# Hybrid layer with a mixture of experts: one staging buffer less for the expert weights, and another order of the splits

## The chip, the cores and the metric

One core of a Trainium2 chip runs the whole layer. The metric is the device time of one execution in microseconds, the median of three runs. The engines are named as the profile names them: PE (TensorE), DVE (VectorE), ACT (ScalarE), POOL (GpSimd) and SP (SyncE, which here only issues transfers).

## The reference, cut to what matters

The layer mixes 2048 latent tokens of width 1024 (a recurrence, windowed attention, an output projection) and then sends each token to 2 of 32 experts. The change touches the second half:

```python
def hier_moe(xf, wg, bg, we, be, w1, w3, w2):
    ...
    def run_block(args):
        xblk, e = args
        h = jax.nn.silu(xblk @ w1[e]) * (xblk @ w3[e])
        return h @ w2[e]
    yb = lax.map(run_block, (xb, blk_e)).reshape(n_blocks * MOE_BLK, D)
    y_assign = yb[dest] * gate.reshape(-1)[order][:, None]
    return jax.ops.segment_sum(y_assign, tok_sorted, num_segments=T)
...
x = layer_norm(ALPHA * x + g2 * y.reshape(B, S, D), ln2_g[l], ln2_b[l])
```

Every expert has w1 and w3 (1024x512 each) and w2 (512x1024), in f32.

## The kernel before

**Stages.** The kernel is a row of blocks, one after the other: modulation, projection, recurrence, attention, output, routing, experts, combine (the last LayerNorm). A block begins when all engines have left the one before it.

**Memory.** One tensor, `arena`, holds nearly all working data, and each stage lays it out anew; in some stages the weights lie at its end (`WIN0`, `GATE0`). In the expert stage (`expert_memory`) it holds the split weights of two lanes (`w`), the staging area `st`, and the activations. Before the change these fill its 51712 columns exactly.

**Lanes and steps.** The token units (64 tokens each) are sorted by expert. Lane 0 works through the first half of the units and lane 1 through the second, one unit of each lane per step; 40 steps here. An expert's weights stay in the lane's `w` while its units last. `starts(eng, n)` reads from a table whether a lane is *fresh* at step n, that is, whether it begins a new expert, and how many experts each lane has begun (`own`) or both together (`both`). All engines branch on it with `If`.

**Weights.** Each of the three matrices is 2 pieces of 128x2048 f32 (1 MB). A piece is loaded by SP into the staging area, ACT rounds it to f16 into `whi` (L2048), and DVE writes the remainder as f16 into `wlo` (L2121, helper `low`). PE multiplies with three f16 products (L2200 to L2202). The staging area has 5 pairs of slots: w1 of lane 0, w1 of lane 1, w3 of lane 0, w3 of lane 1, and one pair that both lanes share for w2. A load of a piece waits until DVE has finished with the piece that was in the slot before (`weights`, wait at L1969). SP issues in one fixed order: w2 of step n-1 (lane 0, lane 1), then w1 of step n+1 (both lanes), then w3 of step n+1, and so on; a load that must wait holds all later ones. Five pairs of the first step are loaded during routing.

**Order on each engine in step n** (indices in brackets are the step that the data belongs to):

- PE: up1(n), transposes of y (n-2) (L2257), up3(n), transposes of x (n+1) (L2212), down(n-1). up1 waits for `x_low(n)`, up3 for `h_low(n-1)`, down(n-1) for `h_low(n-1)` and for `scale_y(n-2)`. The transposes of y wait for `keep_y`.
- ACT: `keep_y(n-2)` (L2071), w2 of n-1, w1 of lane 0 (n+1), `silu(n)` (L2060), w1 of lane 1, `x_high(n+1)` (L2055), w3 of lane 0, w3 of lane 1, `h_high(n)` (L2065).
- DVE: w2 of n-1, `scale_y(n-2)` (L2154), w1 of lane 0 and lane 1 (n+1), `hidden(n)` (L2141, needs both lanes of up3(n)), `x_low(n+1)` (L2121, 1024 columns), w3 of lane 0 and lane 1, `h_low(n)` (L2121, 512 columns).
- POOL gathers the tokens of later steps and adds finished rows into DRAM.

A weight split of lane 0 overwrites what PE has just used, so ACT waits for the count of the first lane (`up1_mm`), which PE raises half way through up1.

**The rows of the last LayerNorm** (`combine_ln2`) lie in the staging area; SP loads them when the last w1 split is done (L1984 to L1990), and the combine stage waits for them.

## Time and profile before

| | |
|---|---|
| median of 3 runs | 2077.54 us (2074.08, 2077.54, 2081.28) |
| the profiled execution | 2081.28 us, its span 2079.5 us |
| PE / DVE / ACT / POOL busy | 82% / 70% / 51% / 25% of the span |
| mean granted TensorE clock | 0.923 |
| expert stage | about 1140 to 2001 us of the span |
| weight pieces loaded in it | 192 of 1 MB (32 experts, 6 pieces each) |
| HBM read / written | 343.38 MB / 68.19 MB |

Times in rows of the timeline are microseconds from the start of the span; a row with [x <-engine line] had its engine idle for x before it, until the instruction named.

### The profile page before, as it was taken

To read this page: it belongs to the slowest core of one execution; us is meant where nothing else is said; L and a number is where in the kernel's file an instruction comes from. 1 tells how busy PE (TensorE), PEld (TensorE's weight loads), DVE (VectorE), ACT (ScalarE), POOL (GpSimd) and SP (SyncE) were. 2 spreads that over 40 slices of the span, in tenths; PEclk is the share of its full clock that TensorE was granted. 3 is DMA by queue.
4 is the path that set the end of the run, shared out by engine and by line. 5 is a ranking of instruction groups with operands and counts; after the bars stand their busy time and mean duration, and the time that the engine had idled before them with its cause. 6 is when DMAs were issued, how large, how long until landed. Compare 5 with 4: busy or idle time off the path is not lost. (4 is left out here: it accounts for less than half of the span.)

```text
span 2079.5 us, 76106 instructions
## 1 busy us (share of the span) xinstructions
PE 1713.2 (82%) x31174; PEld 1373.2 (66%) x31176; DVE 1464.5 (70%) x1828; ACT 1066.5 (51%) x1378; POOL 526.5 (25%) x413
## 2 busy tenths in 40 slices
PE   3488888888669997899961689986899799999947
PEld 0266666434257776455541689986899799999932
DVE  2466766388869997788878747777888636578727
ACT  2234343577558886433311535566676435456626
POOL 0000000000047777333322113231323121233213
PEclk7599999999889999899975899998999899999979
DMA  9321211367363331344326576898999748879837
GB/s 375 104 92 56 96 60 52 129 229 259 122 251 124 115 121 40 125 153 159 136 91 223 196 242 206 266 361 316 352 373 342 263 137 280 270 228 368 272 77 278
DMA packets 167293, 412.59 MB, mean 198 GB/s; under 512 B 15977, under 2 KB 24625, under 8 KB 165553
## 3 DMA queue, kind: packets, MB, share of 16 engines
q1 hardware_dynamic: 155554, 369.14, 49.4%
q0 software_dynamic: 11664, 42.47, 8.3%
q8 instruction: 44, 0.72, 0.1%
q14 instruction: 31, 0.25, 0.0%
HBM read 343.38 MB, written 68.19 MB: 198 GB/s over the span
## 5 line engine op out<-in xcount | busy, mean ns | idle before, releaser
L2200 PE MATMUL ps<-arena 128*128 128x64 f16 x7680 | 708.5, 195 | 53.9 <-DVE arena L2121 25.7
L2200 PEld LDWEIGHTS ps<-arena 128*128 128x128 f16 x7680 | 686.5, 99 | 62.5 <-issue 50.4
L2201 PE MATMUL ps<-arena 128*128 128x64 f16 x7680 | 708.3, 195 | 4.7 <-issue 3.9
L2202 PE MATMUL ps<-arena 128*128 128x64 f16 x7680 | 708.2, 195 | 3.9 <-issue 3.0
L2201 PEld LDWEIGHTS ps<-arena 128*128 128x128 f16 x7680 | 686.2, 99 | 6.0 <-issue 5.0
L2202 PEld LDWEIGHTS ps<-arena 128*128 128x128 f16 x7680 | 686.3, 99 | 2.8 <-issue 2.7
L2121 DVE SCALAR_TENSOR_TENSOR arena<-arena 128x2048 f16<-128x2048 f32 (+1 forms) x232 | 457.6, 2012 | 162.9 <-ACT arena L2048 95.5
L2048 ACT ACTIVATE arena<-arena 128x2048 f16<-128x2048 f32 x192 | 359.0, 1904 | 126.3 <-DMA arena<-w 80.0
L644 PE MATMUL ps<-arena 128*128 128x256 f16 (+1 forms) x1680 | 237.7, 303 | 21.1 <-DVE arena L529 21.1
L644 PEld LDWEIGHTS ps<-arena 128*128 128x128 f16 x1680 | 165.8, 100 | 87.3 <-DVE arena L529 15.2
L2015 POOL COPY ix<-gidx 128x1 int32 (+1 forms) x40 | 47.0, 1176 | 531.3 <-DVE arena L2154 531.3
L1161 DVE CUSTOM_DVE_ANT_0 arena<-ps,arena,small 128x640 f32<-128x640 f32 x128 | 112.8, 881 | 16.5 <-issue 7.0
L2055 ACT ACTIVATE arena<-ps 128x1024 f16<-128x1024 f32 x41 | 41.8, 1020 | 156.2 <-PE ps L2212 156.2
L1103 PE MATMUL ps<-arena 128*128 (+3 forms) x768 | 94.3, 260 | 28.9 <-DMA arena<-qT_d 28.2
L1115 PE MATMUL ps<-idn,arena 128*128 128x128 f32 x640 | 93.9, 278 | 20.8 <-DVE arena L1167 9.7
L1203 ACT ACTIVATE arena<-ps 128x640 f16<-128x640 f32 x128 | 90.1, 704 | 37.7 <-PE ps L1134 31.2
L1194 ACT ACTIVATE arena<-arena,small 128x640 f32<-128x640 f32 x128 | 105.0, 820 | 6.3 <-DVE small L1161 6.3
L1167 DVE SCALAR_TENSOR_TENSOR arena<-ps,arena 128x640 f16<-128x640 f32 x128 | 104.8, 819 | 3.6 <-ACT arena L1203 3.6
L2019 POOL DMA_INDIRECT x_d<-arena,ix x40 | 94.9, 2374 | 33.8 <-POOL ix L2015 32.0
L1115 PEld LDWEIGHTS ps<-idn,arena 128*128 128x128 f32 x640 | 68.8, 141 | 47.9 <-issue 28.2
L910 PE MATMUL ps<-arena 128*128 128x512 f16 x384 | 88.4, 385 | 12.1 <-DMA arena<-hT_d 11.8
L1571 PE MATMUL ps<-arena 128*128 128x512 f16 x256 | 97.9, 382 | 0.0
(308 smaller groups left out, 3107.6 us busy)
## 6 DMA issues: line engine op xcount, KB each, us to landing
arena<-w SPq DMA_DIRECT2D x192, 1024.0 KB, 12.0
arena<-hT_d SPq DMA_DIRECT2D x64, 512.0 KB, 6.2
arena<-w_mod SPq DMA_DIRECT2D x16, 1536.0 KB, 8.3
h_d<-arena SPq DMA_DIRECT2D x17, 512.0 KB, 3.0
x_d<-arena SPq DMA_DIRECT2D x17, 512.0 KB, 2.6
arena<-x SPq DMA_DIRECT2D x8, 1024.0 KB, 6.2
hT_d<-arena SPq DMA_DIRECT2D x16, 512.0 KB, 3.1
arena<-x SPq DMA_DIRECT2D x16, 512.0 KB, 4.7
```

Source lines behind the costliest of these rows:

```text
L644: mm = pe.matmul(o, lhs, rhs, start=first and n == 0, stop=last and n == 2)
L1115: mm = pe.transpose(pT(m)[:, q * P:(q + 1) * P], b[f"s{m % 4}"][:, q * P:(q + 1) * P], idn[:])
L1161: nc.vector.tensor_tensor_reduce(b[f"s{m % 4}"], scores_at(m), b[f"mask{j}"], -undo, neg_sink[:, h:h + 1], ALU.add, ALU.min, nm[j][:, h:h ...
L1167: nc.vector.scalar_tensor_tensor(b[f"plo{m % 2}"].bitcast(F16), pT(m), P_SCALE, b[f"phi{m % 2}"].bitcast(F16), ALU.mult, ALU.subtract).the ...
L1194: nc.scalar.activation(b[f"s{m % 4}"], b[f"s{m % 4}"], ACT.Exp, bias=nm[j][:, h:h + 1], scale=-1.0, accum_out=den[j][:, h:h + 1]).then_inc ...
L1571: pe.matmul(o, lhs_hi, whi[:, k, cols], start=(at == 0), stop=False)
L2019: pool.indirect_dma_start(g["x1_d"], bass.IndirectOffsetOnAxis(ix[:, 1:2], 0), b["y0"], None, compute_op=ALU.add)\
L2048: nc.scalar.activation(whi[lane][:, cols], b["st"][:, slot * PIECE:(slot + 1) * PIECE], ACT.Copy, scale=W_SCALE)\
L2121: return nc.vector.scalar_tensor_tensor(dst, src, scale, high, ALU.mult, ALU.subtract)
L2200: pe.matmul(out, whi[lane][:, at:at + P], high, start=first, stop=False)
L2201: pe.matmul(out, whi[lane][:, at:at + P], low, start=False, stop=False)
L2202: return pe.matmul(out, wlo[lane][:, at:at + P], high, start=False, stop=last)
```

## The change

The staging area goes from 5 pairs of slots to 4: w3 of the two lanes now shares one pair, as w2 does. With it:

- `stage_slot`, `landed`, `hi`, `lo` and `of_lane` treat w3 like w2; loads and splits of w3 count by `both`.
- SP no longer loads w3 of lane 1 during routing; it is the first weight load of the expert stage (`weights(second, 1, 1, 1)`).
- ACT splits w3 of lane 0 before `x_high(n+1)`, once PE has finished the first lane of up3(n); w3 of lane 1 stays behind `x_high`.
- DVE splits w1 of lane 0 ahead of `scale_y(n-2)`, and w3 of lane 0 ahead of `hidden(n)`; w3 of lane 1 stays behind `x_low`. In the prologue w3 of lane 0 stands ahead of `x_low(0)`.
- The LayerNorm rows get 2048 columns of their own and are loaded at the start of the expert stage; the wait and the loads at its end go.
- The arena shrinks from 51712 to 50500 columns, which moves `WIN0` and `GATE0`.

```diff
-ARENA = 51712
-WIN0 = ARENA - KD * D_IN
+WIN0 = 50500 - KD * D_IN
...
 def stage_slot(kind, lane, p):
-    return (2 * kind + lane) * PER + p if kind < 2 else 4 * PER + p
+    return lane * PER + p if kind == 0 else (kind + 1) * PER + p
...
-            for e, kind, lane in ((e0, 0, 0), (e1, 0, 1), (e0, 1, 0), (e1, 1, 1), (e0, 2, 0)):
+            for e, kind, lane in ((e0, 0, 0), (e1, 0, 1), (e0, 1, 0), (e0, 2, 0)):
...
-        return pair[kind][lane] if kind < 2 else pair[2]
+        return pair[0][lane] if kind == 0 else pair[kind]
...
             sp.dma_start(b["g2"], g["mod_rows"][0:1, 5 * D:6 * D].to_broadcast([P, D])).then_inc(g2_ld, 16)
+            for row, dst in enumerate(combine_ln2(arena).values()):
+                sp.dma_start(dst, g["ln2"][row:row + 1, :].to_broadcast([P, D])).then_inc(sem("h_ld"), 16)
...
             second = table(sp, TAB_E1, 0, NE - 1)
+            weights(second, 1, 1, 1)
             for_step(1, (0, 1))
             weights(second, 2, 1, 1)
             for_step(2, (0, 1))
@@
             for_step(step_count(sp, 1), (2,))
-            turns = starts(sp, steps)[1]
-            sp.wait_ge(lo[0][0][0], lo[0][0][1] + PER * turns[0])
-            sp.sem_inc(g["alone"], 1)
-            for row, dst in enumerate(combine_ln2(arena).values()):
-                sp.dma_start(dst, g["ln2"][row:row + 1, :].to_broadcast([P, D])).then_inc(sem("h_ld"), 16)
@@ ACT
                 silu(n)
                 with act.If(fresh[1] == 1):
                     split(0, 1, own[1])
+                with act.If(fresh[0] == 1):
+                    act.wait_ge(up3_mm, START + 2 * n + 1)
+                    split(1, 0, both[0])
                 x_high(n + 1)
-                for lane in range(2):
-                    with act.If(fresh[lane] == 1):
-                        split(1, lane, own[lane])
+                with act.If(fresh[1] == 1):
+                    split(1, 1, both[1])
                 h_high(n)
             for lane in range(2):
                 split(0, lane, 0)
+            split(1, 0, 0)
             x_high(0)
-            split(1, 0, 0)
-            split(1, 1, 0)
+            split(1, 1, 1)
@@ DVE
+                fresh, own, both = starts(dve, n + 1)
+                with dve.If(fresh[0] == 1):
+                    split(0, 0, own[0])
                 if at_least(n, 2):
                     scale_y(n - 2)
-                fresh, own, both = starts(dve, n + 1)
-                for lane in range(2):
-                    with dve.If(fresh[lane] == 1):
-                        split(0, lane, own[lane])
+                with dve.If(fresh[1] == 1):
+                    split(0, 1, own[1])
+                with dve.If(fresh[0] == 1):
+                    split(1, 0, both[0])
                 hidden(n)
                 x_low(n + 1)
-                for lane in range(2):
-                    with dve.If(fresh[lane] == 1):
-                        split(1, lane, own[lane])
+                with dve.If(fresh[1] == 1):
+                    split(1, 1, both[1])
                 h_low(n)
             dve.wait_ge(g2_ld, START + 16)
             for lane in range(2):
                 split(0, lane, 0)
+            split(1, 0, 0)
             x_low(0)
-            split(1, 0, 0)
-            split(1, 1, 0)
+            split(1, 1, 1)
@@ PE
             def up3(n):
                 if isinstance(n, int) and n == 0:
-                    for done, base in lo[1]:
-                        pe.wait_ge(done, base + PER)
+                    pe.wait_ge(lo[1][0], lo[1][1] + 2 * PER)
...
 def expert_memory(arena):
-    return arena_slices(arena, 0, [("w", 2 * WSZ), ("st", 5 * PER * PIECE), ...])
+    return arena_slices(arena, 0, [("w", 2 * WSZ), ("st", 4 * PER * PIECE), ..., ("l2g", D), ("l2b", D)])
```

## Rows read from the trace of the kernel before

**Rows 1.** Two neighbouring `x_high` on ACT: start, duration, instruction, idle before.

```profile
1771.86 1.02 ACT L2055 ACTIVATE arena<-ps 128x1024 f16<-128x1024 f32 x1 [7.17 <-PE ps L2212]
1790.79 1.02 ACT L2055 ACTIVATE arena<-ps 128x1024 f16<-128x1024 f32 x1 [3.30 <-PE ps L2212]
```

**Rows 2.** One group of transposes on PE.

```profile
1182.18 1.07 PE L2212 MATMUL ps<-idn,arena 128*128 128x128 f32 x8
```

**Rows 3.** Windows of the expert stage: length, busy (instructions) per engine, clock, DMA share, GB/s.

```profile
1362.00:1470.00 108.00, 87.23 (x2527) 85.80 (x2524) 87.48 (x50) 75.28 (x52) 29.61 (x16) 0.91 0.97 343
1470.00:1576.00 106.00, 97.17 (x2990) 95.90 (x2986) 90.16 (x53) 74.24 (x53) 32.99 (x20) 0.97 1.02 363
...
1670.00:1990.00 320.00, 315.05 (x9862) 311.98 (x9857) 199.41 (x130) 162.66 (x127) 82.10 (x66) 1.00 0.76 250
```

**Rows 4.** DVE groups by form in the expert stage: busy, mean ns, idle before and releasers.

```profile
L2121 DVE SCALAR_TENSOR_TENSOR arena<-arena 128x2048 f16<-128x2048 f32 x192 | 432.5, 2288 | 100.5 <-ACT arena L2048 95.5 <-DMA arena<-mod_rows 4.4 <-issue 0.4
...
L2154 DVE SCALAR_TENSOR_TENSOR arena<-ps,gslot,arena 128x1024 f32<-128x1024 f32 x39 | 49.9, 1279 | 49.3 <-PE ps L2257 49.3
```

**Rows 5.** Start of the expert stage, timeline of DVE and of PE.

```profile
1140.03 8.90 DVE L2121 SCALAR_TENSOR_TENSOR arena<-arena 128x2048 f16<-128x2048 f32 x4 [4.36 <-DMA arena<-mod_rows]
...
1150.12 0.23 PE L2200 MATMUL ps<-arena 128*128 128x64 f16 x1 [4.84 <-DVE arena L2121]
...
1159.02 0.19 PE L2200 MATMUL ps<-arena 128*128 128x64 f16 x1 [1.60 <-DVE arena L2121]
```

**Rows 6.** A weight piece loaded alone: its issue on SP and the ACT split behind it.

```profile
1177.58 0.37 SPq L1663 DMA_DIRECT2D arena<-w  x1
...
1182.57 1.91 ACT L2048 ACTIVATE arena<-arena 128x2048 f16<-128x2048 f32 x1 [6.75 <-DMA arena<-w]
```

**Rows 7.** Step 10, both lanes fresh at step 11: DVE, then PE at up1(11) and up3(11).

```profile
1371.00 8.88 DVE L2121 SCALAR_TENSOR_TENSOR arena<-arena 128x2048 f16<-128x2048 f32 x4
...
1380.41 1.21 DVE L2121 SCALAR_TENSOR_TENSOR arena<-ps,arena 128x1024 f16<-128x1024 f32 x1
...
1381.75 0.20 PE L2200 MATMUL ps<-arena 128*128 128x64 f16 x1 [1.65 <-DVE arena L2121]
...
1391.99 0.20 PE L2200 MATMUL ps<-arena 128*128 128x64 f16 x1 [0.45 <-DVE arena L2121]
```

**Rows 8.** Step 12, both lanes fresh at step 13: PE at down(11) and up1(13), ACT, up3(13).

```profile
1426.85 0.21 PE L2200 MATMUL ps<-arena 128*128 128x64 f16 x1 [7.63 <-DVE arena L2154]
...
1438.39 0.23 PE L2200 MATMUL ps<-arena 128*128 128x64 f16 x1 [4.38 <-DVE arena L2121]
...
1439.96 1.91 ACT L2048 ACTIVATE arena<-arena 128x2048 f16<-128x2048 f32 x1 [3.15 <-DMA arena<-w]
...
1451.67 0.24 PE L2200 MATMUL ps<-arena 128*128 128x64 f16 x1
```

**Rows 9.** Step 20, both lanes fresh at step 21: ACT, the last w3 piece of lane 1.

```profile
1615.45 1.91 ACT L2048 ACTIVATE arena<-arena 128x2048 f16<-128x2048 f32 x1 [2.05 <-DMA arena<-w]
```

**Rows 10.** Step 18, lane 0 alone fresh at step 19: DVE, ACT, and PE at down(17).

```profile
1562.10 1.28 DVE L2154 SCALAR_TENSOR_TENSOR arena<-ps,gslot,arena 128x1024 f32<-128x1024 f32 x1
...
1563.25 1.91 ACT L2048 ACTIVATE arena<-arena 128x2048 f16<-128x2048 f32 x1 [0.80 <-DMA arena<-w]
...
1568.66 1.91 ACT L2048 ACTIVATE arena<-arena 128x2048 f16<-128x2048 f32 x1 [0.30 <-DMA arena<-w]
...
1563.52 0.19 PE L2200 MATMUL ps<-arena 128*128 128x64 f16 x1 [0.46 <-DVE arena L2154]
```

**Rows 11.** Step 33: DVE at w1 of lane 0 behind `scale_y`, PE at down(32).

```profile
1862.99 4.48 DVE L2121 SCALAR_TENSOR_TENSOR arena<-arena 128x2048 f16<-128x2048 f32 x2
...
1866.32 0.19 PE L2200 MATMUL ps<-arena 128*128 128x64 f16 x1
```

**Rows 12.** The LayerNorm rows' loads, and ACT's first instruction of the combine stage.

```profile
1961.55 0.88 SPq L1990 DMA_DIRECT2D arena<-ln  x2
...
2014.71 1.06 ACT L2369 ACTIVATE arena<-arena 128x1024 bf16<-128x1024 f32 x1 [14.46 <-PEq L1958]
```

More of the change, by code:

```diff
@@ L119, in hybrid_layer @@
         small = sb("small", [P, 640])
-        arena = sb("arena", [P, ARENA])
+        arena = sb("arena", [P, 50500])
         gslot = sb("gslot", [P, STEPS])
@@ L158 @@
 REST = D_IN - D_RNN
-GATE0 = ARENA - KD * D_RNN
+GATE0 = 50500 - KD * D_RNN
 def split_w_in(arena):
@@ L1645, in stage_slot @@
 def stage_slot(kind, lane, p):
-    return (2 * kind + lane) * PER + p if kind < 2 else 4 * PER + p
+    return lane * PER + p if kind == 0 else (kind + 1) * PER + p
 def landed(g, slot):
-    if slot < 6:
-        return g["sem"](f"g_st_ld{slot}"), START
-    return [(g["sem"](name), base) for name, base in (("d_p", HEADS_DONE), ("d_pv", HEADS_DONE), ("d_es", START + T_LAT), ("d_o", START + T_LAT))][slot - 6]
+    return (g["sem"](f"g_st_ld{slot}"), START) if slot < 6 else (g["sem"](("d_p", "d_pv")[slot - 6]), HEADS_DONE)
 def load_piece(sp, g, e, kind, lane, p):
@@ L1976, in for_step @@
                         with sp.If(fresh[lane] == 1):
-                            weights(table(sp, (TAB_E0, TAB_E1)[lane], n, NE - 1), kind, lane, own[lane] if kind < 2 else both[lane])
+                            weights(table(sp, (TAB_E0, TAB_E1)[lane], n, NE - 1), kind, lane, own[lane] if kind == 0 else both[lane])
             second = table(sp, TAB_E1, 0, NE - 1)
+            weights(second, 1, 1, 1)
             for_step(1, (0, 1))
@@ L2280, in expert_memory @@
 def expert_memory(arena):
-    return arena_slices(arena, 0, [("w", 2 * WSZ), ("st", 5 * PER * PIECE), ("x", D), ("xh", D // 2), ("xl", D // 2), ("s", D_EXP), ("h", D_EXP),
-                                   ("hh", D_EXP // 2), ("hl", D_EXP // 2), ("yT", D), ("y0", D), ("g2", D)])
+    return arena_slices(arena, 0, [("w", 2 * WSZ), ("st", 4 * PER * PIECE), ("x", D), ("xh", D // 2), ("xl", D // 2), ("s", D_EXP), ("h", D_EXP),
+                                   ("hh", D_EXP // 2), ("hl", D_EXP // 2), ("yT", D), ("y0", D), ("g2", D), ("l2g", D), ("l2b", D)])
 def combine_ln2(arena):
-    return arena_slices(arena, STAGE0, [("l2g", D), ("l2b", D)])
+    rows = expert_memory(arena)
+    return {name: rows[name] for name in ("l2g", "l2b")}
 def phase_combine(nc, env):
```

6 lines of the change are left out of this document (2 added, 4 removed).

## The prediction

> **What bounds the kernel now.** I read the windows first, then DVE's groups by form, then the timelines of ACT, DVE and PE step by step, and last the transfers. Outside the expert stage the change moves only addresses, so the argument lies between about 1140 and 2001 us of the span.
>
> A step that nothing disturbs takes 18.93 us, the distance of neighbouring `x_high` [rows 1], and PE is then busy without a gap (315.05 of 320 us in the last window [rows 3]). It holds two groups of transposes, 1.07 us each [rows 2], and three equal products (up1, up3, down), so a product is (18.93 - 2.14) / 3 = 5.6 us. From 1362 to 1576 us PE is busy for only 184 of 214 us, and the transfers carry 343 to 363 GB/s [rows 3]: there new experts follow each other closely.
>
> I counted the fresh lanes from ACT's timeline: the place of each split (L2048) among `keep_y`, `silu` and `x_high` tells its matrix and lane. Both lanes are fresh at the start and at steps 11, 13 and 21; lane 0 alone at 19, 26, 27, 31, 34, 35 and 36; lane 1 alone at 17 others. That makes 32 experts, 192 pieces [rows 4].
>
> One piece costs 1.9 us on ACT [rows 6]; 2.29 us on DVE [rows 4], 2.2 when several follow each other (8.88 / 4 [rows 7]); loaded alone, 5.0 us from its issue to ACT's start [rows 6]; in a stream 1.048 MB / 363 GB/s = 2.9 us [rows 3]. `x_low` takes 1.2 us, `hidden` before it 0.6 (1371.00 + 8.8 to 1380.41) [rows 7], `scale_y` 1.28 [rows 4].
>
> **The start.** DVE ends the four w1 pieces at 1148.9 and makes `x_low(0)`; PE begins up1(0) on it at 1150.12 [rows 5]. Now two w3 pieces of lane 0 stand between: + 2 x 2.2 = 4.4 us, up1(0) at 1154.5. W3 of lane 1, which used to be there already, is issued piece by piece as DVE ends the pieces of lane 0, at 1151.1 and 1153.3; the second reaches ACT at 1153.3 + 5.0 = 1158.3, leaves it at 1160.2 and DVE at 1162.5 to 1163. up3(0) began at 1159.02 [rows 5], so it is 3.5 to 4.4 us late. What follows (h(0), w2 of lane 0, the load of w2 of lane 1 that waits for it, down(0)) is a chain in which each load waits for a split, so nothing is caught up. **Term: +4.**
>
> **Both lanes fresh (11, 13, 21).** In step 10 DVE works without a break from 1371.00 through four w1 pieces, `hidden` and `x_low(11)`, and PE waits for that until 1381.75 [rows 7]. Two w3 pieces more before `x_low` make up1(11) 4.4 us later, 1386.1; it ends at 1391.8. The w3 load of lane 1 can be issued only as w3 of lane 0 is done on DVE: the second piece at about 1384.3. It arrives at 1389.3 to 1390, leaves ACT by 1392 and DVE by 1394.3; `h_low(10)` ends at 1395. up3(11) began at 1391.99 [rows 7]. So 3 us are left of both delays, for the pieces of lane 1 no longer stand four in a row behind `x_low`. 2 to 3.2: **+2.7**.
>
> In step 12 it is the same where transfers follow each other without a gap. down(11) waited for `scale_y(10)` until 1426.85 and up1(13) for `x_low(13)` until 1438.39; the second w3 piece of lane 0 reached ACT only at 1439.96 [rows 8]. It must now be done on DVE (1444.2) before `x_low(13)` (1446.1), 7.7 us later than before. The second w3 piece of lane 1 is issued at 1444.3, arrives at 1449.5 and is done at 1453.9; up3(13) begins at about 1455 instead of 1451.67 [rows 8], +3.3. SP holds the loads behind it back for some 4 us. But the next thing that held the stream before was w2 of lane 1 at step 13, behind the split of w2 of lane 0 in step 14, and that split follows `keep_y` and is 2.3 us late by the same count. **+2.3.**
>
> At 21 `x_low` is again 4.4 us longer in coming, but there the last w3 piece of lane 1 reached ACT only at 1615.45 even before [rows 9], so that part of the delay which step 19 (below) brings had been waited for anyway. Following the chain to the end of up3(21) leaves 0 to 1.5: **+0.5**.
>
> **Lane 0 alone fresh.** DVE's order becomes w1 of lane 0, `scale_y`, w3 of lane 0, `hidden`, `x_low`. At 19 the pieces come late, as the transfers are behind. `scale_y(16)` was done at 1563.4 and down(17) started on it at 1563.52; ACT began the second w1 piece at 1563.25 [rows 10]. That piece is ready for DVE at 1565.2 and done at 1567.5, `scale_y` now ends at 1568.8 and down(17) starts at 1568.9: 5.4 us later. The second w3 piece reaches ACT at 1568.66 [rows 10] and leaves DVE at 1573.3; `hidden` and `x_low(19)` end at 1575.1. So up1(19) starts at 1575 to 1576, where it started at 1563.52 + 5.7 = 1569.2. The granted clock fell where PE had idled 7.63 us [rows 8] (0.91 over that window, against 1.00 later [rows 3]), and may fall in this gap of 5 too. 5.8 to 6.9: **+6.5**.
>
> At 26, 27, 31, 34, 35 and 36 the loads come early. Let E be the end of up3(n). ACT may split w3 of lane 0 from E - 2.8 (half a product), its pieces done at E - 0.9 and E + 1.0; DVE is done with them at E + 3.5, with `hidden` at E + 4.2 and `x_low` at E + 5.4. up1(n+1) starts at E + 1.07 + 5.6 = E + 6.7. So the 4.4 us on DVE lie behind the transposes and down(n-1), with 1.3 us to spare; if that cover were gone, the part beyond it would be paid. It is used up where w2 pieces stand ahead: for 34 (step 33) and 36 (step 35). There w1 of lane 0 began at 1862.99, right behind `scale_y`, and down(32) at 1866.32 [rows 11]. With w1 first, `scale_y` ends at 1861.7 + 4.4 + 1.28 = 1867.4 and down(32) waits for it, + 1.1; `x_low` ends at 1867.4 + 4.4 + 0.6 + 1.2 = 1873.6 where up1(34) could start at 1866.32 + 5.6 = 1871.9. 1.1 to 1.9 each: **+3** for the two.
>
> **Parts at nothing.** Lane 1 alone fresh (17 times): order and waits as before, 0. A w3 load now waits for the other lane's last split; nearest is w3 of step 31 behind that of step 30: DVE is done 3.5 us into step 30, a piece alone takes 5.0 and the second 2.9 more, and ACT wants it about 16 us in. The LayerNorm rows: two loads issued at 1961.55, 53 us ahead of the combine stage's first instruction, which the end of the block released [rows 12]; moved away, 0. At the start they stand behind `g2` in the same queue, while no weights move. If they slowed it, DVE's first split would be up to 2.9 us late (1 MB in the stream); if `g2` comes sooner, because two pieces less lie ahead of it, up to 4.36 us of DVE's idle time [rows 5] could go. Nearest to g2's own path is no change; 0. The extra `If` on ACT and DVE lies under PE's 18.93 us, 0; uncovered, 0.2 to 0.3 us in ten steps by the gaps of that size in the rows [rows 10]. The smaller arena moves addresses alone, 0.
>
> Sum: 4 + 2.7 + 2.3 + 0.5 + 6.5 + 3 = 19. The profiled execution took 2081.28 us (1.8 outside its span), which gives 2100.3; it was the slowest of the three. On the median of 2077.54 the sum gives 2096.5, so 2097.
>
> The trace shows a piece loaded alone to be dearer than one in a stream, 5.0 against 2.9 us [rows 6, 3]. The Trainium skill, "DMA: Bandwidth & Descriptors", Rules for kernel authors, says to issue early and wait late so that the setup overlaps; the change does the opposite for w3 of lane 1, and the trace agrees that this costs. By the about 2.0 us of fixed cost in that page's Anatomy section a lone piece would take about 4.9 us, and the sum would come out about 0.4 us smaller over four places.
>
> **Rivals.** (A) *The delay is absorbed.* From 1362 to 1576 us the transfers are nearly full [rows 3]; where they set the pace, an engine that is 3 to 6 us late costs nothing. Then 11, 13, 19 and 21 together give 0 to 3, the start and the steps 34 and 36 keep theirs, and the sum is 4 + 1.5 + 3 = 8.5: 2086 (2082 to 2089). Against it: down(17) waited for `scale_y` and not for a transfer [rows 10], and the loads wait for splits. The Trainium skill, "DMA: Bandwidth & Descriptors", Specifications, gives about 358 GB/s as a core's limit from HBM; the two windows lie about there, which speaks for A.
>
> (B) *Each hold costs more.* SP's hold idles the transfers for 4 us at 13 and 21 and shifts all that follows by it (+4 beyond the sum), the clock falls after the new gaps (1.5 us at each of 5, +7), and the slack of 1.3 us in the undisturbed lane 0 steps is not there (+1.5 in four, +6). 19 + 17 = 36: 2113 (2107 to 2122).
>
> (C) *Not slower.* DVE is idle before `scale_y`, 49.3 us in all [rows 4], and w1 of lane 0 now falls into that time; if `x_low` then comes sooner at 11, 13 and 21, PE's waits there can go, 1.65 + 4.38 [rows 7, 8] and a third like the first, 7.7 at most. It decides from the point where w3 of lane 0 costs nothing before `x_low`. With the start: -3.7, so 2074 (2072 to 2082). Against it: in step 10 DVE had no idle time to fill [rows 7].
>
> **Chances.** The forecast (2089 to 2107) 0.60, A 0.16, B 0.14, C 0.10. A measurement of this kernel tells a change from none from about 0.3% on, 6 us: below 2071 or above 2084. Most of C and a third of A lie inside. Faster 0.03, same 0.11, slower 0.86. The range takes in A's upper part and B's lower one and leaves out C: 2084 to 2110.
>
> **What would show it.** Start: up1(0) about 14.5 us after DVE's first split instead of 10.1, up3(0) about 4 later. Step 10: six pieces on DVE before `x_low`, and the first w3 issue of lane 1 only after the w3 of lane 0. Step 18: PE idle about 5 us before down(17), released by `scale_y`. Steps 26, 27, 31 and 35: about 19 us as before. The combine stage: as long as before. I am wrong if the stretch with full transfers keeps its length (A), if undisturbed steps with lane 0 fresh grow (B), or if `x_low` comes as early as before in steps 10, 12 and 20 (C).

## The result, and the profile after

The changed kernel takes 2115.36 us (median of four runs, 2105.33 to 2122.25); beside it on the same chip the kernel before takes 2077.85 us (four runs). The ratio is 1.0175, 95% interval [1.0146, 1.0203]. It is slower, as forecast, but by 37.5 us where the forecast had 19.5, and outside its range (2084 to 2110).

By the ratio the loss is 36 us; the runs below put it at 34 to 37. The profiled execution of the changed kernel took 2105.5 us (span 2103.7). Of the thirteen executions of this kernel on record (2105.33 to 2122.25 us) only one was faster, by 0.2 us, and eleven took 2107 or more. So its rows show where the time goes and somewhat too little of it, and a second execution of the same kernel (below, "after_again", span 2111.9 us) stands beside it. The line numbers moved: the SP load is L1660, ACT's split L2041, `x_high` L2048, `keep_y` L2064, DVE's `low` L2117, `scale_y` L2150, PE's products L2198 to L2200, its transposes of x L2210 and of y L2254.

PE's waits in the expert stage of the kernel before (line, releaser: us in total, times, longest):

```profile
PE ps L2200 <- DVE arena L2121: 25.7, 11, 7.7
PE ps L2200 <- DVE arena L2154: 24.7, 6, 7.6
...
PE ps L2257 <- ACT arena L2071: 14.0, 5, 4.4
PE ps L2212 <- DMA arena<-h_d,ix: 8.0, 1, 8.0
```

The same of the changed kernel:

```profile
PE ps L2198 <- DVE arena L2150: 41.4, 10, 13.8
PE ps L2198 <- DVE arena L2117: 37.0, 14, 9.0
PE ps L2210 <- DMA arena<-h_d,ix: 10.9, 2, 10.3
PE ps L2254 <- ACT arena L2064: 9.4, 5, 3.9
```

Waiting for `scale_y` grew by 16.7 us, waiting for `x_low` (and the other remainders) by 11.3, for the gathered tokens by 2.9; waiting for `keep_y` shrank by 4.6. Together 26.3 us, where the span grew by 24.2. The loss is PE waiting, and the largest part of it behind `scale_y`, for which the forecast had one place of any size (step 18). In after_again the same waits grew by 27 us where the span grew by 32.4; the other 5 are PE itself, as the part on the clock below shows.

The three windows that answer to [rows 3] (length, busy and instructions of PE, PEld, DVE, ACT, POOL, granted clock, DMA share, GB/s):

```profile
1362.00:1470.00 108.00, 78.51 (x2219) 77.29 (x2218) 74.06 (x42) 64.38 (x45) 23.78 (x14) 0.86 0.90 307
1470.00:1576.00 106.00, 97.45 (x3012) 96.63 (x3010) 88.59 (x52) 73.62 (x51) 32.99 (x20) 0.96 1.01 362
1670.00:1990.00 320.00, 308.49 (x9672) 307.03 (x9669) 200.90 (x129) 164.81 (x128) 81.45 (x68) 0.98 0.81 263
```

In the first window PE, DVE, ACT and the transfers all do less than before, 307 GB/s against 343: no engine and no transfer is fuller than before; each waits for the other. The granted clock is 0.86 there against 0.91. The last window now begins some 25 us earlier in the work, in steps 23 and 24, which wait for experts in both kernels; hence 308.5 us of PE instead of 315.

**The start**, which answers to [rows 5]: DVE, SP, ACT and PE.

```profile
1143.54 13.30 DVE L2117 SCALAR_TENSOR_TENSOR arena<-arena 128x2048 f16<-128x2048 f32 x6 [4.40 <-DMA arena<-mod_rows]
...
1154.87 0.40 SPq L1660 DMA_DIRECT2D arena<-w  x1
1157.07 0.39 SPq L1660 DMA_DIRECT2D arena<-w  x1
...
1161.63 1.91 ACT L2041 ACTIVATE arena<-arena 128x2048 f16<-128x2048 f32 x1 [9.39 <-DMA arena<-w]
1164.36 1.91 ACT L2041 ACTIVATE arena<-arena 128x2048 f16<-128x2048 f32 x1 [0.82 <-DMA arena<-w]
...
1158.03 0.23 PE L2198 MATMUL ps<-arena 128*128 128x64 f16 x1 [7.00 <-DVE arena L2117]
1168.76 0.20 PE L2198 MATMUL ps<-arena 128*128 128x64 f16 x1 [2.37 <-DVE arena L2117]
```

Six pieces stand ahead of `x_low(0)`, and up1(0) begins 14.5 us after DVE's first piece, as predicted. The two w3 pieces of lane 1 are issued at 1154.87 and 1157.07 and start on ACT 6.8 and 7.3 us later, not 5.0; up3(0) is 25.2 us behind DVE's first piece instead of 19.0, so +6.2 and not +4.

**Step 10**, which answers to [rows 7]: DVE, SP, ACT, PE.

```profile
1371.67 8.90 DVE L2117 SCALAR_TENSOR_TENSOR arena<-arena 128x2048 f16<-128x2048 f32 x4 [2.60 <-ACT arena L2041]
1380.48 1.28 DVE L2150 SCALAR_TENSOR_TENSOR arena<-ps,gslot,arena 128x1024 f32<-128x1024 f32 x1
1381.68 8.89 DVE L2117 SCALAR_TENSOR_TENSOR arena<-arena 128x2048 f16<-128x2048 f32 x4
...
1388.59 0.38 SPq L1660 DMA_DIRECT2D arena<-w  x1
1390.81 0.37 SPq L1660 DMA_DIRECT2D arena<-w  x1
...
1393.66 1.91 ACT L2041 ACTIVATE arena<-arena 128x2048 f16<-128x2048 f32 x1 [5.82 <-DMA arena<-w]
1397.82 1.91 ACT L2041 ACTIVATE arena<-arena 128x2048 f16<-128x2048 f32 x1 [2.25 <-DMA arena<-w]
...
1392.43 0.22 PE L2198 MATMUL ps<-arena 128*128 128x64 f16 x1 [4.77 <-DVE arena L2117]
1401.29 0.32 PE L2254 MATMUL ps<-idn,arena 128*128 128x128 f32 x1 [1.53 <-ACT arena L2064]
```

DVE works from 1371.67 to 1392.3 without a gap, with six pieces of step 11 between, and PE waits 4.77 us for `x_low(11)` where it waited 1.65. SP issues w3 of lane 1 at 1388.59 and 1390.81, as DVE ends the w3 pieces of lane 0; they reach ACT 5.1 and 7.0 us later.

**Step 12**, which answers to [rows 8]: ACT at the second w1 piece of lane 0, then DVE, then PE at down(11), up1(13) and the transposes of y.

```profile
1437.75 1.91 ACT L2041 ACTIVATE arena<-arena 128x2048 f16<-128x2048 f32 x1 [0.73 <-DMA arena<-w]
...
1439.80 2.29 DVE L2117 SCALAR_TENSOR_TENSOR arena<-arena 128x2048 f16<-128x2048 f32 x1 [0.35 <-ACT arena L2041]
1442.01 1.28 DVE L2150 SCALAR_TENSOR_TENSOR arena<-ps,gslot,arena 128x1024 f32<-128x1024 f32 x1
...
1443.43 0.21 PE L2198 MATMUL ps<-arena 128*128 128x64 f16 x1 [13.77 <-DVE arena L2150]
1454.70 0.23 PE L2198 MATMUL ps<-arena 128*128 128x64 f16 x1 [3.87 <-DVE arena L2117]
1465.59 0.47 PE L2254 MATMUL ps<-idn,arena 128*128 128x128 f32 x1 [3.94 <-ACT arena L2064]
```

This is the gap that the forecast left out. Before, `scale_y(10)` needed only the w2 pieces ahead of it. Now the two w1 pieces of lane 0 stand ahead of it too; the second reaches ACT at 1437.75, `scale_y` runs at 1442.01, and down(11) waits 13.77 us instead of 7.63. The transposes of y waited for `keep_y` in the kernel before, too, in step 11 and in step 13:

```profile
1390.46 1.09 PE L2257 MATMUL ps<-idn,arena 128*128 128x128 f32 x8 [2.93 <-ACT arena L2071]
...
1450.13 1.69 PE L2257 MATMUL ps<-idn,arena 128*128 128x128 f32 x8 [3.60 <-ACT arena L2071]
```

**Step 18**, which answers to [rows 10], PE at down(17); and **step 33**, which answers to [rows 11], PE at down(32):

```profile
1585.73 0.21 PE L2198 MATMUL ps<-arena 128*128 128x64 f16 x1 [5.87 <-DVE arena L2150]
...
1889.78 0.19 PE L2198 MATMUL ps<-arena 128*128 128x64 f16 x1 [1.16 <-DVE arena L2150]
```

Both are as predicted: about 5 us released by `scale_y` in step 18, and 1.1 in step 33.

**The clock and PE's own pace.** Right behind the wait of 5.87 us in step 18 the changed kernel has this window of 4 us (columns as in [rows 3]):

```profile
1586.00:1590.00 4.00, 4.00 (x79) 4.00 (x77) 4.00 (x3) 2.29 (x2) 3.17 (x2) 0.50 0.77 307
```

The granted clock is 0.50, its lower level, and PE does 79 matmuls; in the 4 us from 1591 it is 1.00, and PE does 141. At the same place the kernel before has 1.00 and 140. About 4.8 us of PE's work fall on the lower level, which by these counts costs some 2 us (an estimate). The expert stage as a whole, in the kernel before and in after_again:

```profile
1140.03:2001.00 860.97, 781.17 (x23686) 771.50 (x23687) 576.99 (x352) 476.26 (x353) 212.74 (x158) 0.95 0.81 272
1141.84:2034.00 892.16, 786.51 (x23687) 775.41 (x23688) 577.00 (x352) 476.26 (x353) 206.13 (x158) 0.94 0.79 265
```

For the same matmuls PE is busy 5.3 us longer: these are the 5 us that the waits leave out. The first execution has 779.7 us there, less than the kernel before, mostly because its undisturbed steps ran at 18.7 us, where those of the other two need 18.9 to 19.1 on average, all at a granted clock of 1.00. Why it was quicker in them is not known; these 6.8 us are most of the 8.2 by which its span is shorter than that of after_again.

Where the time comes in, by the starts of `x_high` (growth of each stretch against the kernel before, us; the first column is the start of the stage, by DVE's first piece, and "10 to 12" runs from `x_high(10)` to `x_high(12)`). The length of step n is told below as the time from `x_high(n-1)` to `x_high(n)`. arena_full and ln_late (both below) are the changed kernel but for addresses and one load:

| kernel | start | to step 10 | 10 to 12 | 12 to 15 | 15 to 18 | 18 to 22 | 22 to 34 | 34 to 40 | rest |
|---|---|---|---|---|---|---|---|---|---|
| forecast | 0 | 4 | 2.7 | 2.3 | 0 | 7 | 0 | 3 | 0 |
| after | 3.5 | 3.0 | 4.3 | 6.0 | 0.0 | 7.8 | -2.3 | 2.5 | -0.6 |
| after_again | 1.8 | 6.0 | 5.7 | 5.8 | 0.0 | 11.1 | -0.2 | 3.5 | -1.1 |
| arena_full | -0.5 | 1.0 | 6.7 | 6.1 | 0.1 | 11.3 | 2.2 | 3.4 | -0.4 |
| ln_late | -0.8 | 5.1 | 6.1 | 4.3 | 0.0 | 12.3 | -0.8 | 3.3 | -1.0 |
| order_only | -3.1 | -2.2 | 1.5 | -0.5 | 0.0 | 7.6 | 1.0 | 3.2 | -0.6 |
| share_only | -2.8 | 6.1 | 7.2 | 2.7 | 0.0 | 4.2 | -0.4 | 0.0 | -1.2 |
| w1_behind_scale | -4.0 | 2.5 | 5.3 | 2.1 | 0.0 | 8.2 | -1.1 | 2.4 | 2.0 |
| act_issues | 0.3 | 3.7 | 9.5 | 10.4 | 0.0 | 14.3 | -0.4 | 3.2 | -0.5 |
| w3_first | -1.2 | 5.2 | 1.8 | 2.3 | 0.1 | 5.3 | -0.8 | 3.3 | 0.5 |
| early_w2 | 1.5 | -7.2 | -0.2 | 1.1 | 0.1 | -0.7 | 0.7 | -0.3 | -0.5 |

The four executions of the changed expert stage (after, after_again, arena_full, ln_late) differ by 4 to 5 us in the first two columns, at 18 to 22 and at 22 to 34, and by about 2 at 10 to 12 and 12 to 15. The usual growth at 18 to 22 is 11 to 12, and the 7.8 of the first execution is the exception.

### The profile page after: what moved, and what is told of

Read it like the earlier page. It is cut to its first block and busy times, and to the rows that moved or that the text cites. A ratio compares the mean times of both kernels' runs of the same rounds, so it can differ in the third digit from the quotient of the medians.

```text
span 2103.7 us, 76229 instructions
## 1 busy us (share of the span) xinstructions
PE 1710.5 (81%) x31174; PEld 1373.8 (65%) x31176; DVE 1465.6 (70%) x1828; ACT 1066.9 (51%) x1378; POOL 527.3 (25%) x413
## 5 line engine op out<-in xcount | busy, mean ns | idle before, releaser
L2198 PE MATMUL ps<-arena 128*128 128x64 f16 x7680 | 708.4, 196 | 84.9 <-DVE arena L2150 41.4
L2198 PEld LDWEIGHTS ps<-arena 128*128 128x128 f16 x7680 | 688.3, 100 | 87.6 <-issue 70.7
L2200 PE MATMUL ps<-arena 128*128 128x64 f16 x7680 | 708.0, 196 | 0.3 <-issue 0.2
L2200 PEld LDWEIGHTS ps<-arena 128*128 128x128 f16 x7680 | 688.1, 100 | 2.2 <-issue 2.2
L2117 DVE SCALAR_TENSOR_TENSOR arena<-arena 128x2048 f16<-128x2048 f32 (+1 forms) x232 | 458.7, 2013 | 214.8 <-ACT arena L2041 138.7
L2041 ACT ACTIVATE arena<-arena 128x2048 f16<-128x2048 f32 x192 | 359.5, 1904 | 168.6 <-DMA arena<-w 111.7
L2008 POOL COPY ix<-gidx 128x1 int32 (+1 forms) x40 | 55.7, 1392 | 546.9 <-DVE arena L2150 546.9
L1102 PE MATMUL ps<-arena 128*128 (+3 forms) x768 | 94.3, 260 | 30.8 <-DMA arena<-qT_d 30.1
L2048 ACT ACTIVATE arena<-ps 128x1024 f16<-128x1024 f32 x41 | 41.7, 1016 | 115.4 <-PE ps L2210 115.4
L2012 POOL DMA_INDIRECT x_d<-arena,ix x40 | 90.3, 2257 | 33.8 <-POOL ix L2008 31.2
```

The source lines that it names most:

```text
L1102: mm = pe.matmul(scores_at(m)[:, o:o + ln], q, keys, start=(part == 0), stop=(part == 1))
L2041: nc.scalar.activation(whi[lane][:, cols], b["st"][:, slot * PIECE:(slot + 1) * PIECE], ACT.Copy, scale=W_SCALE)\
L2117: return nc.vector.scalar_tensor_tensor(dst, src, scale, high, ALU.mult, ALU.subtract)
L2198: pe.matmul(out, whi[lane][:, at:at + P], high, start=first, stop=False)
L2200: return pe.matmul(out, wlo[lane][:, at:at + P], high, start=False, stop=last)
```

## The experiments

The experiments ran in three groups; the kernels of a group ran on one chip and share the runs of the kernel before. Five pairs are the staging area of before, four pairs that of the change.

**The order alone, in five pairs (order_only).**

```diff
# before, ACT; DVE has the same order and w1 of lane 0 ahead of scale_y
                 silu(n)
                 with act.If(fresh[1] == 1):
                     split(0, 1, own[1])
+                with act.If(fresh[0] == 1):
+                    act.wait_ge(up3_mm, START + 2 * n + 1)
+                    split(1, 0, own[0])
                 x_high(n + 1)
-                for lane in range(2):
-                    with act.If(fresh[lane] == 1):
-                        split(1, lane, own[lane])
+                with act.If(fresh[1] == 1):
+                    split(1, 1, own[1])
```

> Five pairs of staging slots as before, but the splits in the changed order on ACT and DVE (prologue and steps). Theory 1, the order on DVE makes the loss (w1 of lane 0 ahead of scale_y, w3 of lane 0 ahead of hidden and x_low): about 25 us slower than before (4 at the start, 12 at steps 11, 13, 21, 6 to 8 at step 19, 3 at 34 and 36), and DVE's six pieces ahead of x_low in step 10. Theory 2, the shared w3 slots make it, because SP holds all later loads: within 6 us of before. Theory 3, something outside the expert stage (addresses of a smaller arena): no change here, and the expert stage as long as before.

Measured: 2088.08 us against 2077.18, ratio 1.0055 [1.0036, 1.0073]: +11, between what the theories said. The loss is at 18 to 22 and at 34 to 40; the start costs nothing, and steps 11 and 13 almost nothing. PE in step 12:

```profile
1428.38 0.21 PE L2205 MATMUL ps<-arena 128*128 128x64 f16 x1 [12.98 <-DVE arena L2157]
```

down(11) waits 12.98 us behind `scale_y` here too, but what it loses comes back: up1(13) waits 3.06 us, 1.3 less than before, and the transposes of y, which waited 3.60 us for `keep_y` before, do not wait. With five pairs the new wait takes the place of old ones.

**The sharing alone, in the old order (share_only).**

```diff
# after; ACT and DVE in the order of before
                 x_high(n + 1)
-                with act.If(fresh[1] == 1):
-                    split(1, 1, both[1])
+                for lane in range(2):
+                    with act.If(fresh[lane] == 1):
+                        split(1, lane, both[lane])
```

> Four pairs of slots, w3 shared, as changed, but the splits on ACT and DVE in the order of before (both w3 splits behind x_high and x_low, both w1 splits behind scale_y). Theory 1 (order): 8 to 14 us slower than before, from the start and from the later w3 load of lane 1 at 11, 13 and 21; step 19 as before. Theory 2 (held loads): as slow as the changed kernel or slower, 35 us or more, since w3 of lane 0 is now done later still.

Measured: 2097.03 against 2077.18, 1.0088 [1.0059, 1.0116]: about +18 to 20, again between the theories. It costs where both lanes are fresh: at the start, where up3(0) waits 9.77 us for w3 of lane 1 instead of 1.60, and in steps 11 and 13, where PE waits for `keep_y`:

```profile
1400.55 1.97 PE L2249 MATMUL ps<-idn,arena 128*128 128x128 f32 x8 [9.71 <-ACT arena L2064]
...
1462.90 1.97 PE L2249 MATMUL ps<-idn,arena 128*128 128x128 f32 x8 [6.40 <-ACT arena L2064]
```

`keep_y` stands on ACT behind the last w3 piece of lane 1, which comes late. Before, these waits were 2.93 and 3.60 us; in step 21 it is 8.88 instead of 4.38. So past the start the sharing is paid in ACT's queue, not in DVE's. It looks like the dearer half, though the two intervals just overlap. The halves give 1.43% and the whole change 1.56 to 1.75%; with intervals of 0.2 to 0.5% on each, that does not show that more comes with both than with each alone. The table agrees: its columns from the start of the stage to step 40 sum to 10.6 us for order_only and 19.8 for share_only, together 30.4, and to 21.3, 31.9, 30.8 and 30.3 for the four executions with both.

**The arena's size (arena_full).**

```diff
-        arena = sb("arena", [P, 50500])
+        arena = sb("arena", [P, 51712])
...
-WIN0 = 50500 - KD * D_IN
+WIN0 = 51712 - KD * D_IN
...
-GATE0 = 50500 - KD * D_RNN
+GATE0 = 51712 - KD * D_RNN
```

> The changed kernel with an arena of 51712 columns again, so that the weights of the earlier stages lie at their old addresses. Theory 1 and 2: same as the changed kernel, 2113 within 4 us. Theory 3 (addresses): the 3.5 us by which the profiled execution reached the expert stage later are gone, 2109.

Measured: 2110.28 against 2077.18, 1.0156 [1.0109, 1.0204]. No difference from the change within an interval of 0.5%; the addresses cost nothing that can be seen.

**The changed kernel once more (after_again)**, no edit.

> The changed kernel once more, for a second profile: its executions lie between 2105 and 2122 us and the one profiled first is at the low end. Theory 1: the same steps are longer, each by the same amount, 2105 to 2115. Theory 2: the additional time lies where transfers follow each other without a gap (steps 11 to 22) and varies there by some 5 to 10 us from one execution to the next.

Measured: 2112.82 against 2077.18, 1.0163 [1.0132, 1.0194]. Its span of 2111.9 us is the usual case. As the second theory said, the stretches where transfers follow each other vary, here by 0 to 3 us each; PE's own pace, which no theory named, varies too. In step 10, SP and ACT:

```profile
1390.12 0.38 SPq L1660 DMA_DIRECT2D arena<-w  x1
1392.33 0.37 SPq L1660 DMA_DIRECT2D arena<-w  x1
...
1397.28 1.91 ACT L2041 ACTIVATE arena<-arena 128x2048 f16<-128x2048 f32 x1 [8.61 <-DMA arena<-w]
1401.25 1.91 ACT L2041 ACTIVATE arena<-arena 128x2048 f16<-128x2048 f32 x1 [2.06 <-DMA arena<-w]
```

From issue to ACT 7.2 and 8.9 us, 2 more than in the first execution; the transposes of y then wait 3.44 us instead of 1.53. In step 12 it is 7.5 and 9.0 (issued at 1452.65 and 1455.27, on ACT at 1460.15 and 1464.27).

**W1 of lane 0 behind `scale_y` again (w1_behind_scale).**

```diff
# after, DVE
-                with dve.If(fresh[0] == 1):
-                    split(0, 0, own[0])
                 if at_least(n, 2):
                     scale_y(n - 2)
+                with dve.If(fresh[0] == 1):
+                    split(0, 0, own[0])
```

> The changed kernel with one edit taken back: DVE splits w1 of lane 0 behind scale_y again. If the w1 pieces ahead of scale_y make the loss at step 19 and at 34 and 36 (down(17), down(32), down(34) released late by scale_y): 7 us faster than the changed kernel, and PE's wait before down(17) gone. If the w3 pieces ahead of hidden make it: within 2 us of the changed kernel, since hidden and x_low stay as late.

Measured: 2100.91 against 2077.71, 1.0119 [1.0097, 1.0140]: 0.37 to 0.56% less than the change in its three forms, some 10 us where 7 were expected. It comes at 12 to 15, where the growth is 2.1 instead of 4.3 to 6.1, and at 18 to 22, where it is 8.2 and three of the four executions of the change have 11 to 12. PE's wait before down(17) is gone (0.43 us), as expected, but step 19 stays 25.0 us long. PE at up1(19):

```profile
1580.74 0.23 PE L2198 MATMUL ps<-arena 128*128 128x64 f16 x1 [5.61 <-DVE arena L2117]
```

With `scale_y` free, PE meets the same gap one product later: `x_low(19)` stands behind the w3 pieces of lane 0. Either gate alone costs step 19 its 5 us, since both wait for the same late pieces.

**Only w3 of lane 0 early, in five pairs (order_w3_only).**

```diff
# before, DVE; ACT as in order_only; w1 of both lanes stays behind scale_y
+                with dve.If(fresh[0] == 1):
+                    split(1, 0, own[0])
                 hidden(n)
                 x_low(n + 1)
-                for lane in range(2):
-                    with dve.If(fresh[lane] == 1):
-                        split(1, lane, own[lane])
+                with dve.If(fresh[1] == 1):
+                    split(1, 1, own[1])
```

> Five pairs of slots; the new place of w3 of lane 0 (ahead of hidden and x_low), the old place of w1 of lane 0 (behind scale_y). The new order as a whole cost 11 us with five pairs, 7.6 of them at steps 19 to 22 and 3.2 at 35 and 37. If the w1 pieces ahead of scale_y make that, this kernel is within 3 us of before; if the w3 pieces do, it stays 8 to 11 us slower.

Measured: 2089.41 against 2077.71, 1.0054 [1.0036, 1.0071], the same as with w1 moved too (1.0055), so the w3 pieces alone carry that loss. Beside an early w3, an early w1 costs nothing in five pairs.

**ACT issues w3 of lane 1, so SP holds nothing back (act_issues).** Where both lanes are fresh, the load of w3 of lane 1 goes from SP's queue to ACT's, behind `x_high`.

```diff
# after, ACT; SP leaves this load out where both lanes are fresh
                 x_high(n + 1)
+                with act.If(pair == 3):
+                    e = table(act, TAB_E1, n + 1, NE - 1)
+                    for p in range(PER):
+                        act.wait_ge(lo[1][0], lo[1][1] + PER * both[1] + p - 1)
+                        load_piece(nc.scalar, g, e, 1, 1, p)
                 with act.If(fresh[1] == 1):
                     split(1, 1, both[1])
```

> The changed kernel, but where both lanes are fresh (steps 11, 13 and 21) ACT issues the two loads of w3 of lane 1 once DVE has freed the slots, so SP is not held and the loads behind go on. If the hold of the other loads makes the loss there: the transfers have no gap at step 12, the stretch from step 12 to 15 gets about 5 us shorter and the kernel 5 to 8 us faster than the changed one. If the late arrival of the w3 pieces themselves makes it: within 3 us of the changed kernel.

Measured: 2121.04 against 2077.71, 1.0205 [1.0180, 1.0230]. Expected were 5 to 8 us less than the change, or the same; it is 6 to 10 us more, with intervals that overlap those of the change a little, and longer than all four executions of the change at 10 to 12, 12 to 15 and 18 to 22. ACT in step 12, then PE:

```profile
1452.92 0.40 ACTq L1660 DMA_DIRECT2D arena<-w  x1
1455.61 0.38 ACTq L1660 DMA_DIRECT2D arena<-w  x1
1465.29 1.91 ACT L2043 ACTIVATE arena<-arena 128x2048 f16<-128x2048 f32 x1 [11.36 <-DMA arena<-w]
1470.59 1.91 ACT L2043 ACTIVATE arena<-arena 128x2048 f16<-128x2048 f32 x1 [3.39 <-DMA arena<-w]
...
1474.06 0.47 PE L2261 MATMUL ps<-idn,arena 128*128 128x128 f32 x1 [9.62 <-ACT arena L2066]
```

The loads leave at the same place as in after_again, but the four loads that stood behind them in SP's queue have now left before them (SP issues at 1442.70, 1443.42, 1448.24 and 1450.45) and are in flight with them: 12.4 and 15.0 us from issue to ACT instead of 7.5 and 9.0, and `keep_y` keeps PE waiting 9.62 us instead of 2.65. So here SP's hold is no cost that can be saved by this edit: it shields the urgent load. The Trainium skill, "DMA: Bandwidth & Descriptors", Issuing engines are not separate DMA queues, says that transfers issued from different engines end up on the same 16 DMA engines and interleave; this run agrees, with 4.9 and 6.0 us.

**W3 of lane 0 ahead of w1 of lane 1 (w3_first)**, on SP, ACT and DVE, so that the shared pair comes free sooner.

```diff
# after, DVE; ACT and SP's order alike
-                with dve.If(fresh[1] == 1):
-                    split(0, 1, own[1])
                 with dve.If(fresh[0] == 1):
                     split(1, 0, both[0])
+                with dve.If(fresh[1] == 1):
+                    split(0, 1, own[1])
```

> The changed kernel, but SP, ACT and DVE all take w3 of lane 0 ahead of w1 of lane 1, so that w3 of lane 0 has left its slots 4.4 us sooner and the two w1 transfers of lane 1 fill the time in which w3 of lane 1 waits for them. If the late arrival of w3 of lane 1 is the price of the shared slots at steps 11, 13 and 21: those steps get 3 to 5 us shorter each and the kernel 8 to 12 us faster than the changed one (2102). If DVE's six pieces ahead of x_low are the price (they are still six): within 3 us of the changed kernel.

Measured: 2095.07 against 2072.83, 1.0100 [1.0085, 1.0116]: 0.56 to 0.75% less than the change in its forms, 12 to 16 us, where 8 to 12 were expected. ACT in step 12, from `x_high` on, and PE at the transposes of y:

```profile
1445.20 1.01 ACT L2048 ACTIVATE arena<-ps 128x1024 f16<-128x1024 f32 x1
1446.10 1.90 ACT L2041 ACTIVATE arena<-arena 128x2048 f16<-128x2048 f32 x1
1453.66 1.91 ACT L2041 ACTIVATE arena<-arena 128x2048 f16<-128x2048 f32 x1 [5.66 <-DMA arena<-w]
...
1457.13 0.32 PE L2254 MATMUL ps<-idn,arena 128*128 128x128 f32 x1 [0.22 <-ACT arena L2064]
```

The first w3 piece of lane 1 is there when ACT is done with `x_high`, and the transposes wait 0.22 us instead of 3.94, though down(11) still waits 13.45 for `scale_y`. So it is the late arrival of w3 of lane 1 that this edit removes, and with it 12 to 16 of the 34 to 37 us.

**The LayerNorm rows at the end (ln_late).**

```diff
# after, SP: the loads of the LayerNorm rows
             sp.dma_start(b["g2"], ...)
-            for row, dst in enumerate(combine_ln2(arena).values()):
-                sp.dma_start(dst, g["ln2"][row:row + 1, :].to_broadcast([P, D])).then_inc(sem("h_ld"), 16)
...
             for_step(step_count(sp, 1), (2,))
+            for row, dst in enumerate(combine_ln2(arena).values()):
+                sp.dma_start(dst, g["ln2"][row:row + 1, :].to_broadcast([P, D])).then_inc(sem("h_ld"), 16)
```

> The changed kernel with the LayerNorm rows loaded at the end of the expert stage as before, in their own columns. If their place costs nothing, as predicted: same as the changed kernel within 3 us. If they delay g2 or the first loads at the start: the stretch up to step 4 is 1 to 3 us shorter and so is the kernel.

Measured: 2109.25 against 2072.83, 1.0175 [1.0160, 1.0190]: no difference. The rows are not without effect: with them at the start, PE's first wait for gathered tokens is 9.8 to 10.3 us, and 7.8 here, about as in the kernel before (8.0). But up1(0) waits for the six pieces on DVE anyway and begins 14.5 us after the first of them in both. So 2.3 of the 2.9 us by which that wait grew are covered.

**Another way to change the start (early_w2)**: the kernel before, with w2 of lane 0 of the first expert split in step 0, ahead of `x_high(1)` and `hidden(0)`.

```diff
# before, DVE; ACT alike ahead of x_high
+                if isinstance(n, int) and n == 0:
+                    split(2, 0, 0)
                 hidden(n)
...
                 elif n == 1:
-                    for lane in range(2):
-                        split(2, lane, lane)
+                    split(2, 1, 1)
```

> The kernel before with one edit of its own: the first w2 of lane 0 is split in step 0, ahead of x_high(1) on ACT and of hidden(0) on DVE, so that its slots are free for w2 of lane 1 some 12 us sooner. down(0) waits 7.7 us for that load in the kernel before; hidden(0) and x_low(1) come 1.5 to 3 us later. If loads that wait for a split in the other lane are what costs, 5 us faster than before (2072); if the start is bound otherwise, no change.

Measured: 2069.86 against 2077.71, 0.9965 [0.9953, 0.9977], 7 to 8 us faster than the kernel before, where 5 were expected. The kernel before at down(0), the last product of step 1:

```profile
1190.93 0.21 PE L2200 MATMUL ps<-arena 128*128 128x64 f16 x1 [7.68 <-DVE arena L2121]
```

W2 of lane 0 lay in its slot and w2 of lane 1 could not be loaded until it was split. Splitting it sooner makes PE wait 3.16 us for `x_low(1)` instead of 2.38, and removes the wait of 7.68: it is the same chain of slot, split and load which the change lengthens, shortened.

**W1 of lane 0 ahead of `scale_y`, added to that kernel (early_w2_w1).**

```diff
# early_w2, DVE
+                with dve.If(fresh[0] == 1):
+                    split(0, 0, own[0])
                 if at_least(n, 2):
                     scale_y(n - 2)
-                for lane in range(2):
-                    with dve.If(fresh[lane] == 1):
-                        split(0, lane, own[lane])
+                with dve.If(fresh[1] == 1):
+                    split(0, 1, own[1])
```

> The kernel before with the early first w2 split (2070 us) and, on DVE alone, w1 of lane 0 ahead of scale_y. With five pairs that part of the changed order cost nothing measurable (order as a whole 2088, without it 2089). If it releases x_low sooner where both lanes are fresh: 2 us faster than 2070; if the later scale_y holds down(n-1): 1 to 6 us slower, from step 19 above all.

Measured: 2071.56 against 2072.83, 0.9995 [0.9983, 1.0007], where early_w2 alone had 0.9965: 0.3%, 6 us, the upper end of what was expected. PE at down(17), which waits 0.28 us in early_w2:

```profile
1557.32 0.21 PE L2203 MATMUL ps<-arena 128*128 128x64 f16 x1 [5.87 <-DVE arena L2155]
```

Without the sharing and without an early w3, this order alone makes `scale_y` wait for w1 pieces that are late.

## Why the prediction was right in direction and wrong in size

**The sum.** The forecast had 19 us between the start of the stage and step 40. The four executions of the changed stage have 21.3, 31.9, 30.8 and 30.3. The terms at 11, at 13 and at 19 and 21 together are each some 3 to 4 us too small; the others hold. This explains about 10 of the 18 us that the forecast lacks against the medians. The profiled execution of the kernel before was 3.4 us above its median, which hides as much of the loss; the last 5 lie within what the executions of the changed kernel differ by and were not placed.

**What bounds the kernel.** Right. Where PE is full nothing changes: steps 26, 27 and 31 keep 18.7 to 19.2 us (step 35, which the forecast named beside them, takes 21.1 and 20.8, because down(32) and up1(34) lie in it), and all of the growth is in the start, at 10 to 15, at 18 to 22 and at 34 to 40.

**The start, +4.** The six pieces and up1(0) came as predicted. The price of w3 of lane 1 was too low: it was taken from a piece with an idle queue ahead of it, 5.0 us [rows 6], and took 6.8 and 7.3. The trace of the kernel before had the better price one row on. The next piece there was issued 2.2 us behind the first, at 1179.78, and reached ACT 6.7 us later:

```profile
1186.44 1.91 ACT L2048 ACTIVATE arena<-arena 128x2048 f16<-128x2048 f32 x1 [1.96 <-DMA arena<-w]
```

The second piece of a pair is what the forecast had to price at the start and at 11 and 13. up3(0) was 6.2 us late. At step 10 the four executions stand 3.0, 6.0, 1.0 and 5.1 us behind, so the size fits within what single executions differ by. The cause is the sharing: alone it gives 6.1, and the order alone -2.2, though the forecast let both weigh.

**Both lanes fresh, +2.7 at 11.** The chain was right in kind (six pieces, then `x_low`, and w3 of lane 1 issued only when w3 of lane 0 is split). PE waits 4.77 us for `x_low(11)` and 1.16 for `scale_y(8)`, 4.3 more than before, and 4.4 was predicted. But w3 of lane 1 took 5.1 and 7.0 us from issue to ACT in one execution and 7.2 and 8.9 in the other, where the forecast had 5.0 for the second. The term came to 4.3 and 5.7, and to 6.7 and 6.1 in arena_full and ln_late.

**+2.3 at 13: the step that failed.** The forecast said "In step 12 it is the same where transfers follow each other without a gap" and counted DVE only from `x_low(13)` on. It left two things out. First, it had priced w1 ahead of `scale_y` at 19 but not here, where the pieces come just as late and where its own rows showed down(11) waiting for `scale_y(10)`. That wait grew by 6.1 us. Second, it followed w3 of lane 1 (at 5.2 us for the second piece, where the two, issued at 1450.46 and 1453.08 and on ACT at 1457.57 and 1462.13, took 7.1 and 9.0) only through DVE to up3(13) and not through ACT to `keep_y`, behind which the transposes of y already waited 3.60 us. Whether such a wait costs anything depends on what comes after it, by PE's three waits around step 12 (us):

| kernel | before down(11) | before up1(13) | before the transposes of y | sum |
|---|---|---|---|---|
| before | 7.63 | 4.38 | 3.60 | 15.6 |
| order_only | 12.98 | 3.06 | 0 | 16.0 |
| share_only | 6.39 | 4.28 | 6.40 | 17.1 |
| w1_behind_scale | 6.34 | 11.88 | 0 | 18.2 |
| w3_first | 13.45 | 3.05 | 0.22 | 16.7 |
| after | 13.77 | 3.87 | 3.94 | 21.6 |
| act_issues | 13.10 | 3.74 | 9.62 | 26.5 |

The new order moves the waiting forward and, by itself, adds 0.4. The sharing by itself adds 1.5. Together they add 6.0, as much as the stretch grew (in after_again the same three waits grew by 4.2, in arena_full by 6.0, in ln_late by 4.9): the wait for `scale_y` is paid, and the later arrival of w3 of lane 1 keeps the `keep_y` wait that would have paid it back. w3_first shows it from one side, w1_behind_scale from the other: with w1 of lane 0 behind `scale_y` the stretch grows by 2.1 and PE's wait for `x_low(13)` by 7.5, where the forecast had 2.3 and 7.7. So its term was about the price of a kernel without that edit. The forecast added the edits' delays; it did not ask which old wait would give each one back.

**+0.5 at 21, +6.5 at 19.** For 19 the place, the releaser and the size were right (5.87 us before down(17), step 19 25.0 us instead of 20.1, step 20 two more, which is the lower clock behind the gap: the two steps together grew by 7.0 and 6.8 where the forecast had 5.8 to 6.9 with the clock in it). It is not `scale_y` alone, though: w1_behind_scale has the same 5 us behind `x_low`. At 21 the half microsecond was wrong in the same way as at 11 and 13. The forecast took the delay of w3 of lane 1 as waited for already. up1(21) waits 4.77 and 4.76 us where it waited 1.34, and the transposes of y 0.81 and 3.88 where they waited 4.38. With 0.8 more at down(19), these waits grew by 0.7 and 3.7 us. The stretch from 18 to 22 grew by 7.8 and 11.1, and by 11.3 and 12.3 in arena_full and ln_late, where 7 was predicted.

**34 and 36, +3.** Right: 2.5 to 3.5, and order_only has 3.2.

**Parts at nothing.** The arena (arena_full), the LayerNorm rows (ln_late) and lane 1 alone fresh (15 to 18: 0.0) cost nothing. W1 of lane 0 ahead of `scale_y` was priced only at 19 and at steps 33 and 35, where taking it back saves almost nothing, as w3 of lane 0 costs the same there. In four pairs it costs some 10 us in all, in early_w2 6, in five pairs with an early w3 nothing.

**The rivals.** A, absorption, fell: the first window moves 307 GB/s instead of 343, and the stretch became longer. B named a sum (2113, 2107 to 2122) that fits, but two of its parts fell: with SP's hold taken away the kernel became slower, and the undisturbed steps with lane 0 fresh kept their length. Its third part, the clock, was there in some measure: about 2 us behind the gap of step 18, and 5.3 us more of PE's work over the whole stage in after_again, of which the clock is a part that was not told apart from PE's pace. With two of its three parts gone, the sum of B fits by luck. C fell: `x_low` came later in steps 10, 12 and 20.

**What stays open.** Of the 34 to 37 us the sharing alone makes 18 to 20 and the order alone 11. In step 12 the two together cost more than their sum (6.0 against 1.9 us of waiting), at 10 to 12 less (4.3 to 6.7 against 8.7); whether anything is left over in all, the times cannot tell. Why the same load takes 5.1 us in one execution and 7.2 in another at the same place, and why PE's undisturbed steps took 18.7 us in one and 19.1 in another, was not tried.

## What to carry to other kernels

When two users share a buffer and the second needs it soon after the first, as here where both lanes are fresh, its load leaves the background and joins the critical chain, and its price is then what a load takes among the transfers of that moment, not what it takes alone. When an operation that others wait for is moved behind data that may be late, list every place where that data is late, not only the one where it is easiest to see; and for each new wait look for the old wait behind it that would give the time back, and whether another part of the change keeps that one alive. A load that is held back in order can also keep the transfers free for the one that is urgent, as in act_issues.

## What the runs showed of the hardware that was not expected

- A 1 MB load took 5.0 us from issue to ACT with an idle queue ahead of it [rows 6], 6.7 right behind another one, 6.8 to 7.3 at the start, 5.1 to 9.0 at steps 10 and 12, and 12.4 to 15.0 when four more loads were in flight beside it: transfers in flight together slow each other, and being issued from ACT gave this one no precedence over SP's.
- With a granted clock of 1.00 throughout, the undisturbed steps of one program took 18.7 us in one execution and 19.1 in another, 2%.
- Thirteen executions of the changed kernel spread over 2105 to 2122 us, 0.8%; eighteen of the kernel before in one group over 2072.5 to 2082.1, 0.5%.
- The medians of the kernel before differ between groups of runs by 0.2% (2072.8 to 2077.9 us), two of them taken on a chip of the same number, so kernels of different groups are compared by their ratios here.
